# Four adaLN groups summed by VectorE instead of TensorE in the dense FFN

**Profile.** One profiled execution on the slowest core, in us unless ns is written; L12 is line 12 of the kernel. 1 busy time (PEld: TensorE's weight loads), 2 busy tenths in 40 slices (PEclk: granted clock), 3 DMA queues, 4 the chain that ended last, 5 costly groups with the idle time before them and its releaser, 6 DMA issues.

```text
span 1549.0 us, 24643 instructions
## 1 busy us (share of the span) xinstructions
PE 1472.1 (95%) x9068; PEld 1181.6 (76%) x9068; DVE 1226.3 (79%) x1381; ACT 952.0 (61%) x1075; POOL 180.3 (12%) x166
## 2 busy tenths in 40 slices
PE   4999999999899989999999999999999999999796
PEld 1767499888787568878878878878878878877584
DVE  7835564436355489999999999999999999999997
ACT  3123333334413168878878878878878878877584
POOL 2300089203000010000000000000000000004400
PEclk9899999999999989999999999999999999999999
DMA  9574597777222479999999999999999999999891
GB/s 359 203 272 164 195 364 262 260 286 257 83 83 84 174 278 387 393 347 387 393 351 387 396 341 388 400 339 390 400 344 385 398 351 382 396 353 380 300 371 60
DMA packets 221346, 477.98 MB, mean 309 GB/s; under 512 B 7872, under 2 KB 40800, under 8 KB 221280
## 3 DMA queue, kind: packets, MB, share of 16 engines
q1 hardware_dynamic: 216336, 460.39, 81.8%
q0 software_dynamic: 4656, 16.27, 2.6%
q10 hardware_dynamic: 288, 0.41, 0.1%
HBM read 470.22 MB, written 6.83 MB: 308 GB/s over the span
## 4 chain that ended last, share of the span: by engine, by line
PE 87%; DVE 6%; DMA 2%; issue 2%; ACT 1%; SPq 1%; DVEq 0%; ACTq 0%
PE ps L1782 13%; PE ps L1784 13%; PE ps L1783 13%; PE ps L1797 6%; PE ps L1799 6%; PE ps L1798 6%; PE ps L1578 4%; PE ps L1651 3%; PE ps L1653 2%; PE ps L1655 2%; PE ps L1473 2%; PE ps L1365 2%; DVE w_lo L1305 2%; PE ps L1485 2%; PE ps L1810 2%
## 5 line engine op out<-in xcount | busy, mean ns | idle before, releaser
L1305 DVE TENSOR_TENSOR w_lo<-ring,w_hi 128x1024 fp32r<-128x1024 f32 x672 | 825.3, 1250 | 56.5 <-ACT w_hi L863 22.7
L863 ACT CAST w_hi<-ring 128x1024 fp32r<-128x1024 f32 x672 | 706.4, 1055 | 202.5 <-PE ps L1784 127.9
L1782 PE MATMUL ps<-w_hi,hg_hi 128*128 128x512 f32 x896 | 354.1, 395 | 15.9 <-DVE w_lo L1305 13.6
L1784 PE MATMUL ps<-w_lo,hg_hi 128*128 128x512 f32 x896 | 349.5, 390 | 0.0
L1783 PE MATMUL ps<-w_hi,hg_lo 128*128 128x512 f32 x896 | 349.0, 389 | 0.0
L1782 PEld LDWEIGHTS ps<-w_hi,hg_hi 128*128 128x128 f32 x896 | 168.3, 188 | 54.7 <-DVE w_lo L1305 19.0
L1784 PEld LDWEIGHTS ps<-w_lo,hg_hi 128*128 128x128 f32 x896 | 168.2, 188 | 35.7
L1783 PEld LDWEIGHTS ps<-w_hi,hg_lo 128*128 128x128 f32 x896 | 168.4, 188 | 33.5
L1797 PE MATMUL ps<-w_hi,eT_hi 128*128 128x512 f32 x448 | 178.5, 398 | 5.3 <-DVE w_lo L1305 5.2
L1798 PE MATMUL ps<-w_hi,eT_lo 128*128 128x512 f32 x448 | 174.6, 390 | 0.0
L1799 PE MATMUL ps<-w_lo,eT_hi 128*128 128x512 f32 x448 | 174.6, 390 | 0.0
(11 more groups left out here) (325 smaller groups left out, 1652.2 us busy)
## 6 DMA issues: line engine op xcount, KB each, us to landing
ring<-moe_gate_dram SPq DMA_DIRECT2D x112, 1024.0 KB, 9.3
ring<-moe_up_dram SPq DMA_DIRECT2D x112, 1024.0 KB, 9.1
ring<-moe_down_dram SPq DMA_DIRECT2D x112, 1024.0 KB, 6.3
ring<-w_ada_dram SPq DMA_DIRECT2D x48, 1024.0 KB, 11.0
ring<-w_gate_dram SPq DMA_DIRECT2D x11, 1024.0 KB, 8.3
ring<-w_up_dram SPq DMA_DIRECT2D x11, 1024.0 KB, 10.3
ring<-w_down_dram SPq DMA_DIRECT2D x11, 1024.0 KB, 8.4
ring<-w_in_dram SPq DMA_DIRECT2D x10, 1024.0 KB, 5.4
```

Source lines behind the costliest of these rows:

```text
L863: nc.scalar.copy(w_hi[(U0 + u) % SPLITS][:], ring[:, n % SLOTS, UNIT * (u % 2):UNIT * (u % 2) + UNIT]).then_inc(e_high, 1)
L1305: TTo(w_lo[(U0 + u) % SPLITS][:], ring[:, n % SLOTS, UNIT * (u % 2):UNIT * (u % 2) + UNIT], w_hi[(U0 + u) % SPLITS][:].bitcast(F32), ALU.s ...
L1782: M(bank, hg_hi[:, kk, :], hi[:, part], start=(kk == 0), stop=False)
L1784: ins = M(bank, hg_hi[:, kk, :], lo[:, part], start=False, stop=(kk == KC - 1))
```

**Starting point.**

| what | value |
|---|---|
| time, median of 3 executions | 1545.49 us (1545.38 to 1550.74) |
| the profiled execution's own time | 1551.21 us |
| its span in the profile | 1549.0 us |
| TensorE (PE) busy | 1472.1 us, 95% |
| VectorE (DVE) busy | 1226.3 us, 79% |
| ScalarE (ACT) busy | 952.0 us, 61% |
| GpSimd (POOL) busy | 180.3 us, 12% |
| PE's share of the chain that ended last | 87% |
| granted PE clock, mean | 0.986 |

**Task.**

```python
c_act = jax.nn.silu(c)                       # (1, 1024)
for l in range(DEPTH):                       # DEPTH = 2
    mod = c_act @ w_ada[l] + b_ada[l]        # (1, 6 * 1024)
    sh_m, sc_m, g_m, sh_f, sc_f, g_f = jnp.split(mod, 6, axis=-1)
    ...
    h = modulate(rms_norm(x, norm_ffn_g[l]), sh_f, sc_f)
    f = (jax.nn.silu(h @ w_gate) * (h @ w_up)) @ w_down      # layer 0: 256 tokens, 1024 -> 2816 -> 1024
    ...
    x = x + g_f[:, None, :] * f
```

**Patch.** Of the nine adaLN groups in the gate and up phase, those of groups 1, 4, 7 and 9 are no longer multiplied by `mod_quarters` and copied by `mod_copy`. VectorE multiplies each block of 128 weight rows by its column of `c_act` (one value for each partition) and adds it to `mod_sum`: eight operations of 128x512, two behind each of the group's four weight splits. `mod_join` then reads `mod_sum`. The ring slots of these chunks are released by VectorE. In all other groups the work is the same.

```diff
--- before.py
+++ after.py
@@ -189,6 +189,7 @@
         acc = place("acc", [P, TT, D], offset=r_acc)
 
         mod_part = place("mod_part", [P, 3, 512], offset=r_acc)
+        mod_sum = place("mod_sum", [P, 512], offset=r_acc + 6144)
         lg = place("lg", [P, TT, E], offset=r_chain + 0)
         top = place("top", [P, TT, 8], offset=r_chain + 64)
         idx = place("idx", [P, TT, 8], mybir.dt.uint32, offset=r_chain + 128)
@@ -248,7 +249,7 @@
         loaded = [sem(f"slot{i}_loaded") for i in range(SLOTS)]
         c_in, params_in, const_in, x_in, bc_in, gbias_in, fg_in, stored = (
             sem(n) for n in ("c_in", "params_in", "const_in", "x_in", "bc_in", "gbias_in", "fg_in", "stored"))
-        c_silu, c_spread = sem("c_silu"), sem("c_spread")
+        c_silu, c_spread, mod_summed, sum_step = sem("c_silu"), sem("c_spread"), sem("mod_summed"), sem("sum_step")
         mod_psum, mod_copied, mod_joined, mod_taken, mod_mix, mod_ffn = (
             sem(n) for n in ("mod_psum", "mod_copied", "mod_joined", "mod_taken", "mod_mix", "mod_ffn"))
         x_updated, squares, variance, deviation, normed = (
@@ -302,11 +303,16 @@
 
 
         MODS = [(0, cg) for cg in range(12)] + [(1, cg) for cg in range(12)]
+        DVE_MODS = [MODS[m] for m in (14, 16, 18, 20)]
+        PE_MODS = [mod for mod in MODS if mod not in DVE_MODS]
 
         def stream_mod(l, cg):
             for half in range(2):
-                stream.append((cols(w_ada[l], 4 * half, 4, 512 * cg, 512), (4, 512),
-                               (mod_psum, MODS.index((l, cg)) + 1)))
+                if (l, cg) in DVE_MODS:
+                    used = (mod_summed, 2 * DVE_MODS.index((l, cg)) + half + 1)
+                else:
+                    used = (mod_psum, PE_MODS.index((l, cg)) + 1)
+                stream.append((cols(w_ada[l], 4 * half, 4, 512 * cg, 512), (4, 512), used))
             at_mod[l, cg] = len(stream) - 2
 
 
@@ -671,11 +677,13 @@
 
             def mod_copy(l, cg):
 
-                m = MODS.index((l, cg))
-                act.wait_ge(mod_psum, m + 1)
-                if m >= 3:
-                    act.wait_ge(mod_joined, m - 2)
-                nc.scalar.copy(mod_part[:, m % 3, :], ps[:, mod_bank(m), :]).then_inc(mod_copied, 1)
+                if (l, cg) in DVE_MODS:
+                    return
+                m, n = MODS.index((l, cg)), PE_MODS.index((l, cg))
+                act.wait_ge(mod_psum, n + 1)
+                if n >= 3:
+                    act.wait_ge(mod_joined, MODS.index(PE_MODS[n - 3]) + 1)
+                nc.scalar.copy(mod_part[:, n % 3, :], ps[:, mod_bank(m), :]).then_inc(mod_copied, 1)
 
             def w1_copy(n):
 
@@ -933,6 +941,22 @@
                         dve.wait_ge(mod_taken, m)
                     ins = V.tensor_copy(mod_raw[:, 4 * cg:4 * cg + 4], bank[:, 0:4])
                 ins.then_inc(mod_taken, 1)
+
+            def sum_step_of(d, k):
+
+                l, cg = DVE_MODS[d]
+                if k == 0 and d:
+                    dve.wait_ge(mod_joined, MODS.index(DVE_MODS[d - 1]) + 1)
+                w = chunk(dve, at_mod[l, cg] + k // 4)
+                if k == 0:
+                    ins = TS(mod_sum[:], w[:, 0, :], c_act[:, 0:1], None, ALU.mult)
+                else:
+                    dve.wait_ge(sum_step, 8 * d + k)
+                    ins = STT(mod_sum[:], w[:, k % 4, :], c_act[:, k:k + 1], mod_sum[:], ALU.mult, ALU.add)
+                ins.then_inc(sum_step, 1)
+                if k % 4 == 3:
+                    dve.wait_ge(sum_step, 8 * d + k + 1)
+                    dve.sem_inc(mod_summed, 1)
 
             def finish_mod(l, which):
 
@@ -1181,6 +1205,10 @@
                                     take(*mod)
                             if i == 2 and g - 2 in GU_MODS:
                                 take(*FFN_MODS[GU_MODS.index(g - 2)])
+                            mod = FFN_MODS[GU_MODS.index(g)] if g in GU_MODS else None
+                            if mod in DVE_MODS:
+                                for k in (2 * i, 2 * i + 1):
+                                    sum_step_of(DVE_MODS.index(mod), k)
                         if g:
                             product(g - 1)
 
@@ -1369,8 +1399,14 @@
             def mod_join(l, cg):
 
                 m = MODS.index((l, cg))
-                pe.wait_ge(mod_copied, m + 1)
-                part = mod_part[:, m % 3, :]
+                if (l, cg) in DVE_MODS:
+                    pe.wait_ge(mod_summed, 2 * DVE_MODS.index((l, cg)) + 2)
+                    pe.wait_ge(mod_taken, min(m - 1, 22))
+                    part = mod_sum[:]
+                else:
+                    n = PE_MODS.index((l, cg))
+                    pe.wait_ge(mod_copied, n + 1)
+                    part = mod_part[:, n % 3, :]
                 if cg // 2 in (G_M, G_F):
                     ins = M(ps[:, join_bank(m), :], ones, part, start=True, stop=True)
                 else:
```

**Effect.** Run time stayed within half a per cent, up by 0.22%.

| | kernel before | kernel after |
|---|---|---|
| time, median of the executions measured side by side | 1549.94 us | 1552.76 us |
| ratio after / before | | 1.0022, 95% interval 1.0015 to 1.0028 |
| the profiled execution's own time | 1551.21 us | 1552.48 us |
| its span in the profile | 1549.0 us | 1550.7 us |
| TensorE busy | 1472.1 us | 1463.8 us |

What follows compares the result with a forecast made beforehand. The prediction took TensorE to bound the gate and up phase; -5.8 us (groups 4, 7 and 9) + 4.6 us (group 1) = -1.2 us, so 1544.3 us. It predicted 1544.0 us, range 1539.5 to 1548.5.

Steps and rivals of the forecast that it cites:

- TensorE bounds the phase, and a removed quarter group is worth 1.92 us: Gate and up phase: TensorE's matmuls run back to back; removing four groups' quarters saves at most 7.7 us.
- VectorE has room in groups 4, 7 and 9: Late in the phase a unit needs 2.67 us of VectorE, under 2.88, so these groups give 5.8 us in full.
- The adaLN chunk of group 1 lands late and VectorE stands for it in its order: Group 1: chunk comes at about 208.7 us, VectorE waits from 206.6; second unit ready at about 213, not 210.2.
- Its further units cost 2.0 + 2.0 us against 2.88: Group 1, units after the second: VectorE takes 2.0 + 2.0 us each, against TensorE's 2.88 us.
- the +4.6 of group 1: Group 2 starts at about 226.2 instead of 221.6 us, 4.6 us late, with the quarters' saving already in it.
- strongest way to slower: Beside GpSimd sums take 2 us, not 1: 8 us more in group 1, about 1553 us; no chance of its own.
- slower by over 0.5%: Whole kernel: the outcome that its time rises by more than 0.5%, given a chance of 0.05.
- within 0.5%: Whole kernel: the outcome that its time changes by no more than 0.5%, given a chance of 0.87.
- -1.2 us: Whole kernel: forecast net change, -5.8 us from groups 4, 7 and 9 plus 4.6 us from group 1.

**Why the prediction was right or wrong.**

**The main cause, outright.** The kernel became 3.4 us slower because VectorE's sums of group 1 run beside GpSimd's table work and take 13.4 us there instead of about 6.0 us (0.48 + 0.75 for the first two and 1.60 for each further pair, as in group 7). TensorE had to wait for each weight split that VectorE made behind them. That made group 1 last 24.1 us instead of 14.3 us and cost 9.8 us, while the three other groups gave back 6.0 us. With GpSimd's work begun behind group 1's sums, group 1 took 13.8 us and the kernel 1545.6 us instead of 1552.8; the same delay without the change left the time where it was, at 1550.2 us against 1549.8.

**TensorE bounds the phase, and a removed quarter group is worth 1.92 us: right.** Groups 4, 7 and 9 gave 2.0 us each on average. With these alone the phase was 5.9 us shorter, against a forecast of 5.8 us.

**VectorE has room in groups 4, 7 and 9: right.** With GpSimd idle, a split and two sums took 1.23 + 1.60 us against TensorE's 2.88 us for a unit; a sum took 0.75 us, where 0.72 was estimated. Group 4 ran beside GpSimd too, but beside operations of mostly 0.1 to 1.2 us: two of VectorE's eight operations were clearly slowed, to 1.53 and 1.35 us. TensorE never waited in these groups in the change, also not where the sum of group 9 first waited 7.07 us for the join of group 7.

**The adaLN chunk of group 1 lands late and VectorE stands for it in its order: right, and small.** The forecast had TensorE's second unit ready 2.8 us late, at about 213 us. The chunk landed 1.4 us ahead of the forecast's 208.7 us, as that whole run was about 1.5 us early there; VectorE waited 1.60 us for it, and the second unit began at 211.24 us. With GpSimd away, the whole of this cost TensorE 1.10 us.

**The failed step: "Its further units cost 2.0 + 2.0 us against 2.88".** The forecast gave each further unit of group 1 a split of 2.0 us and a pair of sums of 2.0 us on VectorE, 4.0 us in all. TensorE's second, third and fourth units came 7.07 and 6.23 us apart. The split's 2.0 us held (2.06, 1.85 and 2.08 us). The pairs of sums took 5.16, 4.24 and 2.13 us instead of 2.0. The forecast shared the slow-down of a long operation out by size: half the elements, half the price. The trace shows a wait that is as long as what is left of GpSimd's operation: one sum took 2.83 us because GpSimd's operation of 3.21 us had begun 0.93 us ahead of it. The two pairs that stood between the second and the fourth split took 9.4 us instead of 4.0, so this term is off by 5.4 us, which takes the +4.6 of group 1 to about +10, where 9.8 was measured. The 4.6 us has no full working beside it: 213 us and three times 4.0 us would be 225 us, and the forecast has group 2 begin at 226.2 us. Up to 0.9 us of the 9.8 is TensorE's lower clock at the fourth unit, a follow-up of the same waits.

**The rival that the prediction named.** Its strongest way to slower was this mechanism, with sums of 2 us each beside GpSimd and a time of about 1553 us; "slower by over 0.5%" got a chance of 0.05, and the measured 0.22% stayed inside "within 0.5%", which got 0.87. The sums averaged 1.67 us. That the time came to 1552.8 us is in part luck: the rival wanted 8 us from the sums, they gave 5.4 us, and the starting point was 4.4 us higher than the forecast took it.

**The sign and the size.** With group 1 at +9.8 and the rest at -6.0, the sum is +3.8 us instead of -1.2. That is about the 3.4 us of the ratio. Behind the phase the two profiled executions, one of each kernel, still drifted: the change was 2.2 us behind at the last quarters, 3.7 us behind at layer 1's attention values and 1.7 us behind at the end.

**The starting point.** The predicted time was also 4.4 us low from the outset, as the three executions first seen (1545.49 us) lay at the low end of the nineteen (1549.94 us).

**What the forecast did not see at all.** It took for granted that a gain in the gate and up phase reaches the end. With groups 4, 7 and 9 alone the 5.9 us arrived at layer 1's mixer and were gone behind it: the time was 1550.1 us, that of the kernel before. In its profile TensorE stood for 4.4 us with no wait shown, which began while a 1 MB load filled the DMA engines and lasted until about 2 us after that load and an instruction packet behind it had gone through. Then it ran 32 matmuls in 9.3 instead of 7.2 us, with a granted clock of 0.50 ahead of them and 0.71 over them. With that load alone held back until the burst was over, the gap was 1.1 us and the time 1545.7 us. That the load's place in time cost about 4 us (4.4 us by the medians, 3.4 us by the ratios) is shown by this run. TensorE's clock had little part in it: it fell with the load moved too, and the 32 matmuls then took 8.9 us. That the load did its harm by keeping TensorE's instructions waiting is argued from the packet's place and the word "issue", and was not tested by itself. With all four groups summed by VectorE, TensorE stood there for at most 1.2 us, so the three groups' gain was not lost at that place.

**Ruled out.** TensorE's clock is not the cost. The granted clock fell to 0.50 in parts of 212 to 228 us in the change. With the waits filled by matmuls whose results nobody reads it stayed at 1.00, and the time was 1553.1 us, no better; within group 1 it gave back 0.9 us at the last unit. The late landing of the adaLN chunk is not the cost either: with GpSimd's work moved away VectorE waited longer for it, 3.4 us, and TensorE lost 1.1 us.

**What to carry to other kernels.**

Before work is given to VectorE, look at what GpSimd does in the same stretch. Beside GpSimd's long operations, price every VectorE operation with two SBUF inputs at up to its own time plus the rest of GpSimd's operation, however short it is; many short operations are the worst to put there. Judge the same edit group by group: here three of its four places were good for 2 us each and one cost 9.8 us. And when a stage has become shorter but the end has not, compare the two traces stage by stage behind it. A load that begins at another moment can give the gain back.

**What the runs showed of the hardware that was not expected.**

- VectorE and GpSimd took turns over whole operations. Sums of 128x512 took 0.75 us alone and up to 2.83 us beside GpSimd, and splits of 128x1024 took 1.23 us alone and 1.85 to 2.99 us in group 1. The first operation of a group, which multiplies only, took 0.48 us alone and 1.53 us beside GpSimd in group 4. GpSimd lost as well: its busy time rose from 180.3 to 187.9 us, and its table work ended at 285.1 instead of 279.9 us.
- TensorE can stand inside a dense burst of small matmuls with no wait in the profile. In layer 1's last state read-out the gap was 4.38 us when it began under a 1 MB load and 1.09 us with the load moved behind the burst.
- TensorE's granted clock fell to 0.50 (1.2 GHz) behind waits of 2.4 and 2.5 us in group 1. When only the waits were filled with matmuls whose results nobody reads, it stayed at 1.00 (2.4 GHz), with no gain in the kernel's time, since another engine set the pace of all units but the last.
